# Score products of 64 rows, by turns in both halves of TensorE's rows, in an mLSTM and a differential attention layer

## What was changed

In mLSTM the scores of heads 0 and 1, 2 and 3, 4 and 5 are computed together, after chunks 5, 7 and 9: the two heads lie in rows 0 to 63 and 64 to 127, their products alternate between the two, and the odd head's scores go to bank 3. The gate columns of both follow, in the two halves of bank 5. Heads 6 and 7 stay alone, after chunks 11 and 12. In the differential layer the four products of a head alternate between the components, where they came one component after the other.

```diff
@@ -1888,6 +1888,8 @@
     ML_PAIR = {u: hs[-1] // 2 for u, hs in ML_VALUES.items() if hs[-1] % 2}
     ML_TURNED = {11: (0, 2), 13: (1, 5), 14: (2, 4), 15: (3, 5)}
 
+    score_bank = lambda h: 3 if h in (1, 3, 5) else 4
+
     def ml_projected(eng, u):
 
         if ML_ORDER[u][0] == "g":
@@ -1899,19 +1901,23 @@
         n0 = start["in", i]
 
         def scores(h):
-            r = slice(64 * (h % 2), 64 * (h % 2) + 64)
             if h == 0:
                 pe.wait_ge(ml_c.sem, 1)
             if h in (0, 4):
                 ml_projected(pe, ML_ORDER.index(("k", h // 4)))
             if h:
                 pe.wait_ge(weighed.sem, weighed.count(2, h - 1))
-            nc.tensor.matmul(ps[:, 4, 0:P], qT4[r, h // 2, 0:P], kT4[r, h // 2, 0:P], start=True, stop=True)
-            nc.tensor.matmul(ps[:, 4, P:384], qT4[r, h // 2, P:SEQ], kT4[r, h // 2, :], start=True, stop=True)
-            for t in range(TT):
-                last = nc.tensor.matmul(ps[:, 5, t * P:(t + 1) * P], cgate[:, t, h:h + 1].to_broadcast([P, P]),
-                                        ident, start=True, stop=True)
-            last.then_inc(scored.sem, 1)
+            heads = (h, h + 1) if h < 6 else (h,)
+            pair = tuple((slice(64 * (e % 2), 64 * (e % 2) + 64), score_bank(e)) for e in heads)
+            for r, b in pair:
+                nc.tensor.matmul(ps[:, b, 0:P], qT4[r, h // 2, 0:P], kT4[r, h // 2, 0:P], start=True, stop=True)
+            for r, b in pair:
+                nc.tensor.matmul(ps[:, b, P:384], qT4[r, h // 2, P:SEQ], kT4[r, h // 2, :], start=True, stop=True)
+            for e in heads:
+                for t in range(TT):
+                    c = SEQ * (e % 2) + t * P
+                    last = nc.tensor.matmul(ps[:, 5, c:c + P], cgate[:, t, e:e + 1].to_broadcast([P, P]), ident, start=True, stop=True)
+            last.then_inc(scored.sem, len(heads))
 
         def gates():
             pe.wait_ge(ml_gates.sem, 1)
@@ -1920,7 +1926,7 @@
         def after(u):
             if u == 4:
                 running_sums(pe, i)
-            if u in ML_SCORES:
+            if ML_SCORES.get(u) in (0, 2, 4, 6, 7):
                 scores(ML_SCORES[u])
             if u in ML_TURN:
                 weights_over(pe, ML_TURN[u], 0)
@@ -2044,9 +2050,9 @@
             st, b = ml_st[:, h % 4, :], h % 2
             E = cols(6, 1024 * b + 512, 1024 * b + 896)
             dve.wait_ge(scored.sem, scored.count(2, h))
-            ch.mark(nc.vector.tensor_tensor_reduce(out=E[:, 0:P], in0=ps[:, 5, 0:P], in1=causal[:, 0:P], scale=1.0,
+            ch.mark(nc.vector.tensor_tensor_reduce(out=E[:, 0:P], in0=ps[:, 5, SEQ * b:SEQ * b + P], in1=causal[:, 0:P], scale=1.0,
                                                    scalar=-3.0e38, op0=ALU.add, op1=ALU.max, accum_out=st[:, 0:1]))
-            ch.link(nc.vector.tensor_tensor_reduce(out=E[:, P:384], in0=ps[:, 5, 0:SEQ], in1=causal[:, P:384], scale=1.0,
+            ch.link(nc.vector.tensor_tensor_reduce(out=E[:, P:384], in0=ps[:, 5, SEQ * b:SEQ * b + SEQ], in1=causal[:, P:384], scale=1.0,
                                                    scalar=-3.0e38, op0=ALU.add, op1=ALU.max, accum_out=st[:, 1:2]))
 
             ch.link(nc.vector.tensor_scalar(st[:, 2:4], st[:, 0:2], 0.0, -1.0, ALU.max, ALU.mult))
@@ -2058,9 +2064,9 @@
             dve.wait_ge(exped.sem, exped.count(2, h))
             if h >= 2:
                 dve.wait_ge(p_turned.sem, p_turned.count(2, h - 2))
-            ch.mark(nc.vector.tensor_tensor_reduce(out=Pw[:, 0:P], in0=ps[:, 4, 0:P], in1=E[:, 0:P], scale=0.125, scalar=0.0,
+            ch.mark(nc.vector.tensor_tensor_reduce(out=Pw[:, 0:P], in0=ps[:, score_bank(h), 0:P], in1=E[:, 0:P], scale=0.125, scalar=0.0,
                                                    op0=ALU.mult, op1=ALU.add, accum_out=st[:, 6:7]))
-            nc.vector.tensor_tensor_reduce(out=Pw[:, P:384], in0=ps[:, 4, P:384], in1=E[:, P:384], scale=0.125, scalar=0.0,
+            nc.vector.tensor_tensor_reduce(out=Pw[:, P:384], in0=ps[:, score_bank(h), P:384], in1=E[:, P:384], scale=0.125, scalar=0.0,
                                            op0=ALU.mult, op1=ALU.add, accum_out=st[:, 7:8]).then_inc(weighed.sem, 1)
             dve.wait_ge(weighed.sem, weighed.count(2, h))
             ch.link(nc.vector.scalar_tensor_tensor(out=st[:, 8:10], in0=st[:, 6:8], scalar=-1.0, in1=st[:, 6:8],
@@ -2159,10 +2165,10 @@
                 pe.wait_ge(df_tcopy.sem, df_tcopy.count(0, h + 1))
             if h:
                 pe.wait_ge(peaked.sem, peaked.count(3, h - 1))
-            for c in range(2):
-                r = slice(64 * c, 64 * c + 64)
-                nc.tensor.matmul(ps[:, 4 + c, 0:P], qT8[r, h, 0:P], kT8[r, h, 0:P], start=True, stop=True)
-                last = nc.tensor.matmul(ps[:, 4 + c, P:384], qT8[r, h, P:SEQ], kT8[r, h, :], start=True, stop=True)
+            for q, k, o in ((slice(0, P), slice(0, P), slice(0, P)), (slice(P, SEQ), slice(0, SEQ), slice(P, 384))):
+                for c in range(2):
+                    r = slice(64 * c, 64 * c + 64)
+                    last = nc.tensor.matmul(ps[:, 4 + c, o], qT8[r, h, q], kT8[r, h, k], start=True, stop=True)
             last.then_inc(scored.sem, 1)
 
         def queries_keys(j):
```

## The computation

```python
def step(carry, xs):                       # mLSTM, one chunk of one head
    ...
    dlog = jnp.where(tril, bcum[..., :, None] - bcum[..., None, :] + ig[..., None, :], -jnp.inf)
    ...
    s = jnp.einsum('bhtd,bhsd->bhts', q_, k_) * jnp.exp(dlog - m_out[..., None])
    num = ... + jnp.einsum('bhts,bhse->bhte', s, v_)

def one_block(args):                       # differential attention
    ...
    s = jnp.einsum('bqhcd,bkhcd->bhcqk', qb, kf)      # c: two components of 64
    mask = key_chunk[None, :] <= q_chunk[:, None]
    p = jax.nn.softmax(jnp.where(mask, s, -jnp.inf), axis=-1)
    attn = p[:, :, 0] - lam * p[:, :, 1]
    return jnp.einsum('bhqk,bkhe->bqhe', attn, vf)
```

## Baseline

| what | value |
|---|---|
| time, median of 3 runs | 2434.01 us (2433.36 to 2436.23) |
| the profiled execution's own time | 2434.42 us |
| its span in the trace | 2432.6 us |
| TensorE busy with products | 2365.7 us, 97% of the span |
| VectorE busy | 1481.2 us, 61% |
| ScalarE busy | 1100.9 us, 45% |
| granted TensorE clock, mean | 0.994 |
| DMA engines, mean over the span | 167 GB/s |

### Profiler output for the unedited kernel

One profiled execution on the slowest core, in us unless ns is written; L12 is line 12 of the kernel. 1 busy time (PEld: TensorE's weight loads), 2 busy tenths in 40 slices (PEclk: granted clock), 3 DMA queues, 4 the chain that ended last, 5 costly groups with the idle time before them and its releaser, 6 DMA issues. The chain is left out here.

```text
span 2432.6 us, 42980 instructions
## 1 busy us (share of the span) xinstructions
PE 2365.7 (97%) x18882; PEld 2183.0 (90%) x18882; DVE 1481.2 (61%) x2004; ACT 1100.9 (45%) x1395; POOL 151.1 (6%) x177
## 2 busy tenths in 40 slices
PE   8999999999999999999999999999998999998998
PEld 8999889999999799989889999899997998997997
DVE  5457674565466754568565557755676555866654
ACT  4334743334336543365543345433465334664432
POOL 0100000020000000001210000100001000021000
PEclk9999999999999999999999999999999999999999
DMA  7757355566565365453255554555544555433653
GB/s 232 244 180 161 105 175 189 190 203 210 180 165 153 108 202 189 157 164 106 71 191 190 191 167 139 172 185 185 176 144 162 185 186 177 127 106 105 192 185 117
DMA packets 320810, 405.37 MB, mean 167 GB/s; under 512 B 48688, under 2 KB 281232, under 8 KB 320624
## 3 DMA queue, kind: packets, MB, share of 16 engines
q1 hardware_dynamic: 314960, 383.50, 50.0%
q0 software_dynamic: 5664, 19.13, 2.5%
HBM read 401.55 MB, written 1.05 MB: 166 GB/s over the span
## 5 line engine op out<-in xcount | busy, mean ns | idle before, releaser
L397 ACT CAST w_hi<-raw 128x2048 fp32r<-128x2048 f32 (+2 forms) x363 | 685.8, 1890 | 463.9 <-PE ps L412 404.3
L404 DVE TENSOR_TENSOR w_lo<-raw,w_hi 128x2048 fp32r<-128x2048 f32 (+2 forms) x363 | 815.1, 2270 | 128.4 <-ACT w_hi L397 128.2
L410 PE MATMUL ps<-aT_hi,w_hi 128*128 128x256 f32 x2840 | 809.1, 285 | 0.0
L411 PE MATMUL ps<-aT_lo,w_hi 128*128 128x256 f32 x2840 | 803.3, 283 | 0.0
L412 PE MATMUL ps<-aT_hi,w_lo 128*128 128x256 f32 x2840 | 803.3, 283 | 0.0
L410 PEld LDWEIGHTS ps<-aT_hi,w_hi 128*128 128x128 f32 x2840 | 542.1, 191 | 7.1 <-issue 1.9
L411 PEld LDWEIGHTS ps<-aT_lo,w_hi 128*128 128x128 f32 x2840 | 542.3, 191 | 4.2 <-issue 0.5
L412 PEld LDWEIGHTS ps<-aT_hi,w_lo 128*128 128x128 f32 x2840 | 542.1, 191 | 0.5
L410 PE MATMUL ps<-w_hi,h_hi 128*128 128x512 f32 x928 | 364.0, 392 | 6.1 <-DVE h_lo L1793 4.9
L411 PE MATMUL ps<-w_lo,h_hi 128*128 128x512 f32 x928 | 362.9, 391 | 0.0
L412 PE MATMUL ps<-w_hi,h_lo 128*128 128x512 f32 x928 | 361.7, 390 | 0.0
(11 more groups left out here) (372 smaller groups left out, 1897.9 us busy)
## 6 DMA issues: line engine op xcount, KB each, us to landing
raw<-in_mlp_w SPq DMA_DIRECT2D x128, 1024.0 KB, 5.3
raw<-in_ffn_wd SPq DMA_DIRECT2D x44, 1024.0 KB, 5.0
raw<-in_ffn_wg SPq DMA_DIRECT2D x43, 1024.0 KB, 5.3
raw<-in_ffn_wu SPq DMA_DIRECT2D x43, 1024.0 KB, 5.3
raw<-in_gdn_w_in SPq DMA_DIRECT2D x32, 1024.0 KB, 5.7
raw<-in_mlstm_w_in SPq DMA_DIRECT2D x12, 1024.0 KB, 5.4
raw<-in_diff_w_in SPq DMA_DIRECT2D x12, 1024.0 KB, 5.1
raw<-in_w_in SPq DMA_DIRECT2D x8, 1024.0 KB, 5.2
```

Source lines behind the costliest of these rows:

```text
L397: nc.scalar.copy(used_part(hi_slot(n), n), used_part(raw[:, n % RAW, :], n)).then_inc(hi_ready, 1)
L404: nc.vector.tensor_tensor(used_part(lo_slot(n), n), used_part(raw[:, n % RAW, :], n), used_part(hi_slot(n), n).bitcast(F32), ALU.subtract) ...
L410: nc.tensor.matmul(dst, l_hi, r_hi, start=start, stop=False)
L411: nc.tensor.matmul(dst, l_hi, r_lo, start=False, stop=False)
```

## On the chip

Change in run time: -0.16%.

| | before | after |
|---|---|---|
| time, median of 20 runs | 2435.22 us (2430.57 to 2439.43) | 2431.27 us (2427.31 to 2434.09) |
| ratio, 95% interval | | 0.9984 [0.9977, 0.9990] |
| span of the profiled execution | 2432.6 us | 2432.1 us |
| its own time | 2434.42 us | 2433.91 us |

The account below looks back on a forecast made before the run. The prediction took TensorE to bound both stages; 2.5 us from three mLSTM pairs and 0.2 us from one break, with nothing from the differential layer, made 2434.0 - 2.7 = 2431.3 us, range 2427.5 to 2434.3 us.

Parts of the forecast that it names:

- The bound: Both stages: TensorE limits, busy 97% of the span; work it drops comes off the end, other engines' gains are worth nothing.
- 2.5 us for three pairs: mLSTM scores: two heads side by side take 0.87 us instead of 2 x 0.85, saving 0.83 us a pair.
- the break: mLSTM after chunk 6: nothing left between the chunks, so one break in the weight products goes, saving 0.2 us.
- The differential layer: Differential heads' score products: no gain, as four products take 0.87 us and one mLSTM head's two take 0.85 us.
- The other side: Differential heads: strict alternation spoils the existing overlap, 8 x 0.85 = 6.8 us more, giving 2438.1 us.

## Review

### Why the prediction was right in its time, and where it missed

**The bound.** The prediction took TensorE to be the limit, so that what it no longer does comes off the end. That held: the stretch of the changed mLSTM heads shrank from 57.95 to 54.86 us, and in neither kernel does the trace show a wait of TensorE inside it.

**The main cause.** Scores have 64 rows, so one mLSTM head used half of TensorE's rows and the other half idled. With two heads in the two halves the four products take 0.86 us, as long as the two products of one head did (0.85 us). The changed mLSTM lines alone bring the stretch to the same 54.86 us. With both heads put in one row half, all else as changed, the four products take 1.50 us and the stretch is 1.94 us longer. So of the 3.09 us some 1.94 us come from the row halves and 1.15 us from doing two heads in one place instead of two. The Trainium skill, TensorE: Matmul & The Clock Gate, Part 3 (packing small matmuls), says that matmuls placed in different row groups run concurrently; the 0.86 us against 1.50 us agree.

**The size.** The forecast was a gain of 2.7 us: 2.5 us for three pairs, 0.83 us saved by each, and 0.2 us for one break in the stream of weight products, that is, for what the products around a group of scores lose. The rows show 3.1 us in mLSTM, 0.1 us in the differential layer, and the times 3.95 us, between 2.4 and 5.6 us. The mis-sized term is the break. The size of one was estimated well, though not as less than a step of that stream: a weight product steps by 0.12 us, the last one ahead of a head's scores and the first one behind its gate columns by 0.21 us each, so a break costs 0.18 us. But I counted one, behind the chunk that is left with nothing to do, and all three pairs save one. The pair with that chunk shortens the stretch by 1.02 us; the other two, with other products left in the odd head's place, bring it to 3.09 us, as much each. By the terms of the forecast, with 2 x 0.85 - 0.86 = 0.84 us for a pair, it is 3 x 0.84 + 3 x 0.18 = 3.06 us.

By cause it divides otherwise. Part of the 0.85 us that the prediction took as the price of one head's products is the price of coming to them and leaving them. With the products repeated eight times the first 128 x 128 product took 0.33 us instead of 0.22 us, and the last 128 x 256 product 0.52 us instead of 0.44 us, together 0.2 us; two heads in one row half, which pay it once, took 1.50 us and not 1.7 us. With the break of 0.18 us this makes the 0.38 us that doing two heads in one place is worth. So a pair saves 0.65 us by the row halves and 0.38 us by the place. The Trainium skill, TensorEngine Tiling (Array Packing), Tiling Modes, states under its key properties that a switch of the tiling mode drains TensorE; the extra 0.1 us at either end would fit, but no run here shows that it is this drain.

**The differential layer.** It was forecast to gain nothing, since four products already took 0.87 us where one component alone would need 0.85 us. That held: the differential lines alone gave 2434.67 us beside 2434.26 us, a ratio of 1.0006 [0.9997, 1.0015], with 0.85 us a head. The reason given, that the halves run side by side whatever order the program gives, is too wide. It is true of two products in each half; doing the mLSTM pairs head by head also left the four products at 0.86 us. With every product done eight times, the order component by component took 2507.31 us and the order by turns 2469.80 us: of the first component's sixteen products fourteen ran alone, and only the last two ran beside products of the other half. The change wrote down an order in which the products already ran, because a component has exactly two of them. The Trainium skill, TensorE: Matmul & The Clock Gate, Part 3, also states that matmuls start strictly in program order; here, in the kernel before, the second component's first product stands third in the program, yet all records of both first products come ahead of the program's second product, which starts 0.33 us after them, and the measurement decides.

**The other side.** The feared loss, that strict alternation spoils an overlap that was there (6.8 us), did not come: by turns is the order in which the overlap lasts, 5.44 us a head for eight rounds, against 10.13 us.

**The absolute time.** 2431.3 us was forecast and 2431.27 us measured, closer than the reasoning deserves: the kernel before came out at 2435.22 us in 20 runs, not at the 2434.01 us that I subtracted from, and these 1.21 us happen to offset the gain that I sized 1.25 us below the measured one. That it came so close is luck. Code that is the same in both kernels differed by 2.52 us in the two traces ahead of the mLSTM heads, almost as much as the gain. So two single traces are told apart only by the stretch between landmarks, and the times only by 20 runs of each.

### What to carry to other kernels

Before alternating products between row halves, compare the time of the group with that of one half alone: if they are equal, the overlap is there already, and order is free where only two products of one half stand in a row; with sixteen in a row it cost 4.69 us a head, and numbers between were not tried. Look for the half that idles, and gather small-row products in one place, since each visit to them cost 0.38 us here. A gain of 0.1% is proven by the stretch in the trace, not by a few times.

### What the runs showed of the hardware that was not expected

- An f32 product over one row half overtook a product of the other half that stood ahead of it in the program, but not more than one: with sixteen ahead, fourteen ran alone before the first of the other half started beside the fifteenth, and a head took 10.13 us instead of 5.44 us. What in TensorE sets this reach was not tried.
- Going from full-row products to 64-row ones and back costs 0.1 us each way in the score products' own steps (0.33 instead of 0.22 us, 0.52 instead of 0.44 us), and the weight product ahead of them steps by 0.21 us instead of 0.12 us.
- Two banks and alternating products give no overlap within one row half: 1.50 us for four products, against 0.86 us over both halves.
